# Softmax-times-value products on two 64-row halves of the array, with other work in one block per two groups

**Trace summary.** The page is one execution under the profiler, slowest core; times in us unless marked ns, Lnnn a source line. Parts: engine busy times, 40 slices in busy tenths (PEclk is TensorE's granted clock), DMA queues, the critical chain, the costliest instruction groups (busy, mean ns, idle before and its releaser), DMA issues.

```text
span 2315.1 us, 82824 instructions; the slowest of 8 cores (2305.7 to 2315.1 us)
## 1 busy us (share of the span) xinstructions
PE 2145.5 (93%) x30224; PEld 1248.4 (54%) x30224; DVE 1097.1 (47%) x2194; ACT 2073.2 (90%) x2337; POOL 689.9 (30%) x1167
## 2 busy tenths in 40 slices
PE   5878899999999999999999999999999999999986
PEld 3544455555555555555555555555555555555553
DVE  4565565566555556565555433333433333333213
ACT  3637698899999999999999999999999999999995
POOL 3882442344433344443334411110202020202000
PEclk9988899999999999999999999999999999999998
DMA  8955222321121122112122112121121222121101
GB/s 277 270 173 154 98 75 74 106 76 52 59 63 52 62 71 71 42 60 64 60 63 71 41 57 69 46 84 67 57 76 48 76 75 76 48 85 43 61 2 74
DMA packets 87619, 184.10 MB, mean 80 GB/s; under 512 B 16448, under 2 KB 36672, under 8 KB 87232
## 3 DMA queue, kind: packets, MB, share of 16 engines
q1 hardware_dynamic: 87232, 178.80, 23.6%
HBM read 127.38 MB, written 51.38 MB: 77 GB/s over the span
## 4 chain that ended last, share of the span: by engine, by line
PE 67%; issue 9%; POOL 8%; DVE 7%; ACT 6%; DMA 2%; SPq 1%; DVEq 0%; POOLq 0%; ACTq 0%
PE psum L985 22%; PE psum L954 22%; PE psum L1137 7%; ACT arena L1152 5%; PE psum L1068 4%; PE psum L1083 3%; PE psum L1094 2%; PE psum L1027 2%; PE psum L1002 1%; PE psum L1035 1%; PE psum L1102 1%; POOL arena L1462 1%; DMA ysp<-arena 1%; POOL arena L1457 1%; POOL arena L1460 1%
## 5 line engine op out<-in xcount | busy, mean ns | idle before, releaser
L1152 ACT ACTIVATE arena<-psum 128x1024 bf16<-128x1024 f32 x2048 | 1958.6, 1160 | 117.9 <-PE psum L954 77.4
L985 PE MATMUL psum<-arena 128*128 128x65 bf16 x16384 | 1006.5, 195 | 19.0 <-ACT arena L1152 8.8
L985 PEld LDWEIGHTS psum<-arena 128*128 128x128 bf16 x16384 | 751.3, 98 | 500.9 <-issue 414.5
L954 PE MATMUL psum<-arena 64*128 64x256 bf16 x8192 | 768.9, 275 | 43.9 <-ACT arena L1152 26.9
L954 PEld LDWEIGHTS psum<-arena 64*128 64x128 bf16 x8192 | 253.5, 94 | 380.0 <-issue 320.7
L1137 PE MATMUL psum<-arena 128*128 128x512 bf16 x768 | 248.5, 386 | 4.9 <-DVE arena L1421 2.8
L1421 DVE TENSOR_TENSOR arena<-psum,arena 128x512 f32<-128x512 f32 x96 | 66.3, 691 | 317.2 <-PE psum L1137 317.2
L1539 POOL TENSOR_SCALAR arena<-arena 128x1 f32<-128x1 f32 x48 | 14.9, 311 | 625.5 <-DVE arena L1433 624.9
L1068 PE MATMUL psum<-arena 128*128 128x512 bf16 x384 | 133.9, 380 | 7.6 <-DMA arena<-hts 6.6
L1094 PE MATMUL psum<-arena 128*128 128x256 bf16 x768 | 135.7, 276 | 3.2 <-DVE arena L1421 0.9
L1373 DVE COPY arena<-psum 128x512 f32<-128x512 f32 x96 | 66.1, 688 | 143.3 <-PE psum L1094 87.4
(11 more groups left out here) (94 smaller groups left out, 2265.2 us busy)
## 6 DMA issues: line engine op xcount, KB each, us to landing
arena<-xs SPq DMA_DIRECT2D x80, 512.0 KB, 3.6
arena<-xp SPq DMA_DIRECT2D x64, 512.0 KB, 4.7
yp<-arena SPq DMA_DIRECT2D x32, 512.0 KB, 2.9
hts<-arena SPq DMA_DIRECT2D x48, 256.0 KB, 5.0
arena<-hts SPq DMA_DIRECT2D x24, 512.0 KB, 3.8
arena<-w_in SPq DMA_DIRECT2D x32, 256.0 KB, 6.2
yo<-arena SPq DMA_DIRECT2D x16, 512.0 KB, 2.6
ydf<-arena SPq DMA_DIRECT2D x28, 256.0 KB, 3.2
```

The source lines that it names most:

```text
L954: ins = e.matmul(bank(b)[:, o:o + 256], kT[jb][64 * ab:64 * ab + 64, kt * 128:(kt + 1) * 128], qT[C % 2][64 * ab:64 * ab + 64, hp, :], sta ...
L985: ins = e.matmul(acc(H, t, ab), pT[i % NPT][:, o:o + 128], vx[jb][:, kt, ab, :], start=(kt == 0 and t == 0 and ab == 0), stop=(kt == nkt(C ...
L1152: e.activation(pT[i % NPT][:, 0:512 * len(g)], bank(s_base(i), len(g)), AF.Exp, scale=0.125).then_inc(S["ex"], 1)
```

**Starting point.**

| | us |
|---|---|
| median of 3 runs (lowest to highest) | 2315.18 (2313.82 to 2317.57) |
| profiled execution | 2316.62 |
| span of its slowest core (core 0); all cores | 2315.1; 2305.7 to 2315.1 |
| PE busy | 2145.5 (93%) |
| ACT busy | 2073.2 (90%) |
| DVE busy | 1097.1 (47%) |
| POOL busy | 689.9 (30%) |

**Computes.**

```python
def _mixer_layer(x, ln_w, w_in, q_norm, k_norm, w_f, b_f, w_out):
    h = _rmsnorm(x, ln_w)
    proj = jnp.einsum("bsd,de->bse", h, w_in)
    q, k, v, g_a, u_f, g_f = jnp.split(proj, SPLITS, axis=-1)
    cos, sin = _axial_rope_angles(S)
    q = _apply_rope(_rmsnorm(q.reshape(B, S, N_Q_HEADS, HEAD_DIM), q_norm), cos, sin)
    k = _apply_rope(_rmsnorm(k.reshape(B, S, N_KV_HEADS, HEAD_DIM), k_norm), cos, sin)
    v = v.reshape(B, S, N_KV_HEADS, HEAD_DIM)
    # _block_attention: softmax(q k^T / 8) v for every query head
    y_attn = _block_attention(q, k, v) * jax.nn.silu(g_a)
    # _fourier_mix: real 2-D FFT over tokens and channels, then w_f, b_f
    y_four = _fourier_mix(u_f, w_f, b_f) * jax.nn.silu(g_f)
    y = jnp.concatenate([y_attn, y_four], axis=-1)
    return x + jnp.einsum("bse,ed->bsd", y, w_out)
# then _rmsnorm with final_norm; outputs y_prompt, y_sample
```

**Modification.** The value product of a unit, four matmuls over 128 rows, becomes eight over 64 rows: each half of the key rows goes to its own half of the array and its own bank of sums, upper and lower in turn. The two banks serve every head pair, so the two accumulators used in turn are gone. When a head pair ends, DVE copies the first bank to SBUF, adds the second, and releases both ("sm"); reciprocal and gating read the sum from SBUF. Both halves of the run use two score buffers of two banks and two banks for other work. The other work stands in one block (`row`) for every two groups, between the scores of group i+2 and those of group i+3; the values of groups i and i+1 follow in one run. A new planner (`blocks`) fills a row up to a credit that grows by 740 ns (prompt) or 560 ns (sample) of estimated matmul time per row and is capped at 1000, with 1060 a row in the first chunk. The output projections of prompt chunks 0 and 1 are also left for the sample half, as those of chunks 2 to 15 were before. In the diff `...` marks what is left out: the removed planner, and `needs`, a table of what each part of the other work has to follow.

```diff
--- before
+++ after
@@ -106,6 +106,7 @@
 
 
 SIZES = (2, 2)
+S_BASE = (0, SIZES[0])
 ACC = sum(SIZES)
 N_ACC = 2
 BG = list(range(ACC + N_ACC, 8))
@@ -117,19 +118,8 @@
     GROUPS.append(UNITS[_k:_k + _n])
     _k += _n
 NG = len(GROUPS)
-G2 = NG // 2
 GROUP_OF = {u: i for i, g in enumerate(GROUPS) for u in g}
 UNIT_NO = {u: n for n, u in enumerate(UNITS)}
-
-
-def s_base(i):
-
-    return 2 * (i % 2) if i < G2 else 2 * ((i - G2) % 3)
-
-
-def acc_bank(H):
-
-    return ACC + H % N_ACC if H < 4 * NC_P else 6
 
 
 PARTS = {"tr": 2, "kv": 4, "kg": 5, "u": 8, "u4": 8, "q": 8, "ga": 8, "gf": 8, "out": 8, "fx": 2, "fo": 2}
@@ -145,7 +135,7 @@
     return x[-1] == PARTS[x[0]] - 1
 
 
-DEFERRED = [2, 3, 4, 5, 6, 7, 8, 9, 10, 11, 12, 13, 14, 15]
+DEFERRED = list(range(NC_P))
 
 
 def pass1(lo, hi):
@@ -247,14 +237,6 @@
     return out
 
...
@@ -267,14 +249,7 @@
             todo[-1] += [("dl", DEFERRED[n + 2])]
     if todo:
         todo[0] = [("dl", C) for C in DEFERRED[:2]] + todo[0]
-    given = {}
-    for C in range(NC_P, NCH):
-        room = LAST - FIRST + 1 - cycles(window(C))
-        given[C] = []
-        while todo and (room >= 3 or C == NCH - 1):
-            given[C] += todo.pop(0)
-            room -= 3
-    return given
+    return [x for job in todo for x in job]
 
 
 def tail(C):
@@ -370,7 +345,7 @@
     "eg": lambda x: [(("tg",) + x[1:], 5)],
     "qn": lambda x: [(("qq", x[1]), 7)],
     "kn": lambda x: [(("kq", x[1]), 7)],
-    "of": lambda x: [(("os", x[1]), 8)],
+    "of": lambda x: [(("os", x[1]), 5)],
 }
 
 
@@ -416,157 +391,189 @@
         for u in GROUPS[i]:
             self.unit(u)
 
-    def pair(self, i, at):
-
-        self.upto(i + 3, i + 1)
-        self.upto(i + 3, i + 3)
+    def pair(self, i, row):
+
+        self.upto(i + 2, i + 1)
+        self.plan += self.late
+        self.late = []
+        self.plan += row
+        self.upto(i + 3, i + 2)
         for g in (i, i + 1):
             for u in GROUPS[g]:
                 self.unit(u)
-                self.plan += at.pop(UNIT_NO[u], [])
-
-    def cycle(self, i, burst, at):
...
+POOL_WORK = {"st": (1, 2), "kq": (1, 3), "kn": (1, 9), "qq": (3, 4), "qn": (1, 9), "os": (3, 2)}
...
+def needs(x, gates, written):
...
+def over(xs, a, b):
+
+    tot, c, out = float(sum(cost(x) for x in xs)), 0.0, []
     for x in xs:
+        out.append((a + (b - a) * c / tot, x))
         c += cost(x)
+    return out
+
+
+BLOCK, MORE_AT_TANH, LEAD, FLOATS = 1000, 360, 2.0, 3
+RATE = (740, 560)
+FLOATING = ("sa", "st", "h", "kq", "kn", "qq", "qn", "os", "of", "eg", "tg")
+
+
+def blocks(windows, side, later):
+
+
+    first = {C: UNIT_NO[C, 0, 0] // 4 for C in range(NCH)}
+    first[NCH] = NG // 2
+    k0 = N_EARLY // 2
+    own = []
+    for C, xs in enumerate(windows):
+        own += over(xs, max(k0, first[C] + 1), first[C + 1] - (4 if C else 3))
+    streams = []
+    for xs in (own, over(side, k0, first[NC_P] - 9) + over(later, first[NC_P] + 2, NG // 2 - 3)):
+        streams.append([y for y in xs if y[1][0] in SHORT])
+        streams.append([y for y in xs if y[1][0] not in SHORT])
+    known = set(y[1][:-1] if y[1][0] in PARTS else y[1] for q in streams for y in q)
+    order = [y[1][:-1] for y in own if y[1][0] in ("ga", "gf") and last_part(y[1])]
+    gates = {g: order[n - 2] for n, g in enumerate(order) if n >= 2}
+    done, written, waiting, banks, pool = {}, [], [], [[None, -1], [None, -1]], 0.0
+    out, credit = {}, 0
+
+    def legal(x, k):
+
+        for y, gap in needs(x, gates, written):
+            if y in known and (y not in done or done[y] + gap > 4 * k):
+                return False
+        if x[0] == "yt" and k < first[x[1] // 2 + 1] + 1:
+            return False
+        if cost(x) and (x[0] not in PARTS or x[-1] == 0):
+            return any(b[0] is None and b[1] < k for b in banks)
+        return True
+
+    for k in range(k0, NG // 2):
+        phase = 0 if k < first[NC_P] else 1
+        credit = min(credit + (RATE[phase] if k >= first[1] else 1060), BLOCK)
+        row, used, most, floats = [], 0, credit, 0
+
+        def emit(x):
+
+            nonlocal pool
+            row.append(x)
+            if x[0] not in PARTS or last_part(x):
+                key = x[:-1] if x[0] in PARTS else x
+                done[key] = 4 * k + 1
+                if x[0] in POOL_WORK:
+                    lag, work = POOL_WORK[x[0]]
+                    pool = max(pool, 4 * k + 1 + lag) + work
+                    done[key] = int(pool) + 1
+                if x[0] == "os":
+                    written.append(x[1])
+
+        for y in list(waiting):
+            if floats < FLOATS and legal(y, k) and not any(z[0] == y[0] for z in waiting[:waiting.index(y)]):
+                waiting.remove(y)
+                emit(y)
+                floats += y[0] != "tg"
+                most += MORE_AT_TANH * (y[0] == "tg")
+        while used < most - 100:
+            best = None
+            for q in streams:
+                while q and q[0][1][0] in FLOATING and q[0][0] <= k + LEAD * (1 if q in streams[:2] else 3):
+                    waiting.append(q.pop(0)[1])
+                if q and q[0][0] <= k + LEAD * (1 if q in streams[:2] else 3) + (most > credit) and legal(q[0][1], k) and (best is None or q[0][0] < best[0][0]):
+                    best = q
+            if best is None:
+                break
+            x = best.pop(0)[1]
+            if cost(x):
+                key = x[:-1] if x[0] in PARTS else x
+                if x[0] not in PARTS or x[-1] == 0:
+                    b = min((b for b in banks if b[0] is None and b[1] < k), key=lambda b: b[1])
+                    b[0] = key
+                if x[0] not in PARTS or last_part(x):
+                    b = [b for b in banks if b[0] == key][0]
+                    b[0], b[1] = None, k
+            used += cost(x)
+            emit(x)
+            for y in list(waiting):
+                if floats < FLOATS and y[0] in ("sa", "st", "eg") and legal(y, k) and not any(z[0] == y[0] for z in waiting[:waiting.index(y)]):
+                    waiting.remove(y)
+                    emit(y)
+                    floats += 1
+        out[k] = row
+        credit = max(0, credit - used)
+    left = [x for q in streams for _, x in q] + waiting
+    assert not [x for x in left if cost(x)], left
+    out[NG // 2] = left
     return out
 
 
@@ -588,49 +595,10 @@
         att.single(i)
     plan += last[3:]
     side = [x for it in side_its for x in it] + side_last
-    total = float(sum(cost(x) for x in side))
...
-    for i in range(N_EARLY, G2, 2):
-        att.cycle(i, False, at)
-    for i in range(G2, NG, 2):
-        att.pair(i, at)
-    assert not at
+    rows = blocks([window(C) for C in range(NCH)], side, deferred())
+    for i in range(N_EARLY, NG, 2):
+        att.pair(i, rows[i // 2])
+    plan += rows[NG // 2]
     plan += att.late + tail(NCH - 1)
     return plan
 
@@ -708,10 +676,6 @@
     if _x[0] == "S" and len(_banks) == 8:
         PRE_USE = dict(LAST_USE)
         _banks = BG
-    if _x == ("S", G2 + 2):
-        assert 6 not in _open.values()
-        _banks = BG[1:]
-        OLD_USE = LAST_USE[6]
     _key = None
     if _x[0] in ("y1", "kt", "qt", "yt", "qc"):
         _key = _x
@@ -829,7 +793,7 @@
 
     names = ("lnw_in consts_in late_in gq_in ident_ones ident nh vones qc_mm qc wc st sq1 ms rs h trm hT kvm kx vx um ue ym ye "
              "ksq kss kms krs kn kr ktm kT qm qx qsq qss qms qrs qn qr qtm qT gam gc th gs gfm fxm xT fom fo "
-             "gtm gt zm z qk ex pv ac rc ds kg4 qg4 ktab qtab y ytm yTa om ra bn osq oss oms ors yo").split()
+             "gtm gt zm z qk ex pv sm hf ac rc ds kg4 qg4 ktab qtab y ytm yTa om ra bn osq oss oms ors yo").split()
     S = {n: st.enter_context(nc.semaphore(n)) for n in names}
     for n, k in (("x_in", NX + NX_EARLY), ("stored", NX), ("hs", 3), ("hl", 1), ("dl", 2), ("rk_in", 2), ("rq_in", 2), ("yw", 2), ("yl", 2)):
         for i in range(k):
@@ -886,7 +850,8 @@
     gb = [get((512,), F32) for _ in range(2)]
     th = [get((512,), F32) for _ in range(2)]
     pT = [get((512 * SIZES[n % 2],), BF16) for n in range(NPT)]
-    acs = get((4, 64), F32)
+    lower = get((260,), F32)
+    acs = lower[:, 0:256].rearrange("p (n d) -> p n d", d=64)
     yb2 = get((2, 512), BF16)
     yTa = get((4, 256), BF16)
     yTf = [get((4, 256), BF16) for _ in range(2)]
@@ -894,6 +859,7 @@
     y1b = get((2, 512), BF16)
     xT = [get((512,), BF16) for _ in range(4)]
     rcp = get((4,), F32)
+    sums = get((260,), F32)
     ost = [get((16,), F32) for _ in range(2)]
 
     dy = [kT[0].rearrange("p (n a b) -> p n a b", n=2, b=256)[:, n] for n in range(2)]
@@ -903,12 +869,12 @@
     def bank(i, n=1):
         return psum[:, 512 * i:512 * (i + n)]
 
-    def acc(H, t, ab):
-        return bank(acc_bank(H))[:, (t * 2 + ab) * 65:(t * 2 + ab + 1) * 65]
+    def acc(r, t, ab):
+        return bank(ACC + r)[:, (t * 2 + ab) * 65:(t * 2 + ab + 1) * 65]
 
```

(119 more changed lines are left out.)

37 lines of the change are left out of this document (removed).

**Outcome.** The kernel now needs 6.4% more time.

The changed kernel takes 2464.31 us (2462.73 to 2509.19, 3 runs), 1.064 of the kernel before, interval 1.0614 to 1.0665: 149 us slower, where 45 us faster was forecast.

The account below looks back on a forecast made before the run. PE was taken to set the pace in the prompt half, ACT in the sample half. Saving 55 us in the prompt half and losing about 10 in the sample half gave -45 us: 2270 us, range 2225 to 2375.

Parts of the forecast that it names:

- what a turn of the array costs: Between 64-row scores and 128-row values on PE: about 0.11 us a turn, estimated as much for the way back.
- the two halves work side by side: Value product: the array's two halves run together, so the value stream keeps its 0.24 us a group.
- The failed step: Prompt half: PE's scores, values, other work and turns sum to 1.88 us for two groups, 0.94 a group, tying with ACT.
- 0.11 us a pair for unevenness: Prompt half: uneven blocks, tanh and head ends keep a group near 0.995 us instead of 0.94.
- two score buffers instead of three: Sample half: this and a block between the scores should cost about 10 us.
- The drain of two banks: Head ends, prompt half: copy and add before the next product; with uneven blocks and tanh, a group stays near 0.995 us.
- The rival: Doubled value matmuls limited by instructions, 0.03 us each: +125 us prompt, +85 sample, about 2500; half gives 2370; slower 0.31.
- the forecast size of 55 us: Prompt half: saving 0.055 us a group over 1000 us, 55 us in all.

**Why the prediction was wrong.**

The change made the kernel 149 us slower. The main cause is three waits between the engines that the changed kernel added: for a free buffer of exponentials (63 us), for the drain of both banks of sums at the end of a head pair (63 us), and of blocks of other work for VectorE (26 to 36 us). The doubled number of value matmuls is not the cause: with the new order but the old 128-row products, two accumulators used in turn and no drain, the kernel took 1.0645 of the time before; the changed kernel took 1.064. That run has turns of the array between scores and values in place of the drain, and over the whole run the two come out even.

**Right: what a turn of the array costs, and that the two halves work side by side.** The prediction said that going from 64-row scores to 128-row values costs 0.11 us and that 32 half-size matmuls would take the time of 16. In the changed kernel 32 value matmuls took 0.51 us in the chain of waits, and they start 16 ns apart, where the full ones started 33 ns apart. In the loop that sets the time of the sample half, 16 products over 64 rows took 0.26 us and 8 over 128 rows, turn included, 0.37. The Trainium skill, TensorE: Matmul & The Clock Gate, section Part 3: Packing small matmuls — row/col tiling, says that matmuls on tiles of the array in different rows run at the same time. By that rule the two halves cost no more than one full product, and the trace agrees: 33 ns for two of 64 rows, 33 ns for one of 128.

```profile
1701.19 0.32 PE psum L918 x4
1701.51 0.51 PE psum L950 x32
1702.02 0.33 PE psum L918 x4
```

This is the chain of waits of the changed kernel: scores, 32 value matmuls and scores again, 1.16 us, with no turn between them.

**The failed step: a sum of work was taken for the time.** The prediction added PE's work for two groups, 1.88 us, found it equal to ACT's, and allowed 0.11 us a pair for unevenness. With 86 exponentials in 100 us the two groups took 100 x 2 / 86 = 2.33 us in the prompt half. PE was idle 47 of 300 us there (8 before) and ACT 41 of 300 (22 before). If two engines need almost the same time and hand work to each other through two or three buffers, every order in which one stands for the other is added to that sum. Three such waits were not counted, or far too low:

1. *The third exponential buffer (63 us).* The values of a group now stand behind the scores of group i+3, and the exponential of group i+3 writes into the buffer that just these values free. So 0.40 us of scores, 0.26 us of values, 1.03 us of exponential and 0.22 us of issue between them form a loop of 1.91 us for two groups, where ACT alone needs 1.83. With a fourth buffer (and the tanh of the gates kept in bf16 to make room) the two groups took 1.83 us and the kernel 2400.5 us instead of 2464.3. The loop also passes through one of the two score buffers. The prediction had 10 us for "two score buffers instead of three" and the block between the scores, and nothing for the buffers of the exponentials; the sample half lost 86. Three score buffers in the new order were not tried.
2. *The drain of two banks (63 us).* The prediction named it, with uneven blocks and tanh, as a small item of 0.055 us a group. The new head pair's first product waits for a copy and an add of 0.43 us each, and both banks are in use, so nothing can be done in turn. ACT then stands still once in every head pair. With the drain left out after the first head pair, the four-buffer kernel fell from 2400.5 to 2337.1 us, and the median of the one slow pair of groups in the sample half from 2.49 to 1.89 us. These 63 us include what VectorE gained by having 0.86 us less to do at each of the 96 ends. The Trainium skill, TensorEngine Tiling (Array Packing), section Restrictions and Gotchas, says that different row tiles write to different PSUM banks. By that rule the second accumulator is the price of the 64-row product, and no run here tried one bank.
3. *Blocks that stand behind VectorE (26 to 36 us).* A block stands in front of scores and values, and its first part waits for DVE to empty one of two PSUM banks. Waits of PE for DVE were 19.5 us in 800 of the prompt half before and 70 after, up to 3.7 us at once. Behind the one of 2.40 us at 837 us PE's clock fell to 1.2 GHz. It was at that level for 37.5 us of 900 in the prompt half, and for 3.4 before, which may hold up to 17 us of the loss (an estimate: half of the difference). Cutting part of VectorE's work took 51 to 61 us from the four-buffer kernel, but also 25 us from the kernel before; only the difference belongs to the change. The order is not alone in it: with the old product and no drain the new order had 37 us of such waits, not 70.

With all three taken away the new order took 2285.6 us, and the kernel before with the same cut of VectorE's work 2291.7: level, so over the whole run nothing large is left over.

**The rival was wrong as well.** The prediction's way to a slower kernel was that the doubled matmuls are limited at 0.03 us each. They were not. The time lay on that side for another reason, and beyond the range (2375 at the top), because half of an effect that did not exist had set its upper end. The sum of that rival was off as well: 125 and 85 us on top of 2315 are 2525, and half of it gives 2420, not 2370.

**What the change would have won.** With the three waits gone the prompt half was 22 us shorter than that of the kernel before with the same cut of VectorE's work (1008.6 and 1030.1 us), the sample half 34 us longer (991.8 and 958.3), and the parts ahead of and behind them together 20 us shorter. The direction forecast for the prompt half was right in this sense, and the forecast size of 55 us too large. Even of these 22 us up to 14 may be moved work and not won: the output projections of two more chunks, 64 matmuls of 0.22 us or 14 us of PE, left the prompt half and now lie in the sample half. Where the rest of the sample half's 34 us lies stays open, and the move was not tried alone. No kernel that does all the work and has the new order came below the kernel before: the best, with four buffers, took 2400.5 us.

**What was tried and was not the cause.** Blocks capped at 4 long matmuls left the four-buffer kernel at 1.0372 (1.0369 without the cap). Cutting each block in two made the changed kernel about 50 us slower, which fits the turns of the array that it adds: the step from a value product to other work took 141 ns, against 53 ns without a turn. 64-row products in the old order, in the prompt half alone, cost 7.6%: there other 128-row work stands between single units, and each drain cost PE 1 us. So neither the order nor the product of this change gained when made alone.

**What to carry to other kernels.**

Before adding up the work of two engines that are almost equally busy, write down for each handed-over buffer who frees it and what stands ahead of that in the program order; where a loop that goes once through both engines is longer than the larger sum, the loop is the time. An accumulator spread over both halves of the array took the two banks that had been used in turn here, and its drain then cost PE and ACT as well as VectorE. When work is gathered in blocks to save turns, its waits are gathered too, ahead of what the critical engine needs.

**What was not expected of the hardware.**

Sixteen matmuls of 64 rows and 65 columns, each with its own weights and alternating between the halves of the array, start 16 ns apart, 33 ns for two; full ones of 128 rows with their weights start 33 ns apart. So twice the number of value matmuls, 32768 instead of 16384, added no time to a run of them.

A turn of the array between 64-row and 128-row work shows as 0.21 us in which no weights are loaded, in either direction, and costs about 0.1 us (0.37 us for 8 full values behind scores, 0.26 us for 16 half ones). The timeline of the changed kernel shows it ahead of scores and behind them, and shows no such gap between scores and 64-row values:

```profile
651.01 0.11 PEld L918 LDWEIGHTS psum<-arena 64*128 64x128 bf16 x4 [0.21 <-issue]
651.13 0.65 PEld L950 LDWEIGHTS psum<-arena 64*128 64x128 bf16 x32
...
1905.15 0.10 PEld L1102 LDWEIGHTS psum<-arena 128*128 128x128 bf16 x1 [0.21 <-issue]
```
